# A decoder layer on eight cores: the order of first transfers, modulation blocks, output weights and output tiles

### What does this kernel compute?

```python
def reference(...):
    sh1, sc1, g1, sh2, sc2, g2 = split(c @ w_ada + b_ada, 6)      # 6 x 1024 columns, a row per sequence
    h = x * (1 + sc1) + sh1
    p = h @ w_in                      # fox q,k,v, forget logits; diff q,k,v; gates A and B (D_IN = 5128)
    oa = fox_attention(...)           # 8 heads x 64, causal, forgetting bias from a cumulative sum
    ob = diff_attention(...)          # 4 heads, two maps, V of 128, headwise RMS norm
    # the samples attend over 16 pages of 128 past tokens each, found by page_table
    m = sigmoid(ga) * (oa @ w_branch_a) + sigmoid(gb) * (ob @ w_branch_b)
    x = layer_norm(ALPHA * x + g1 * (m @ w_out))
    h = x * (1 + sc2) + sh2
    f = (silu(h @ w_ffn_gate) * (h @ w_ffn_up)) @ w_ffn_down      # D_FF = 2816
    return layer_norm(ALPHA * x + g2 * f)     # and the new keys, values and log forgets
```

### What was edited?

- SyncE's first transfers: the conditions, then the column biases b_adaT (before: last of the constants), then the first input tiles; x in eight slots instead of four; the samples' input moves into two page slots, so that the r4 region is free for them. The lambda constants and their exponential come after the second chunk of h.
- The 16 ada items: 4 stay in the first stretch, 4 in the second (12 before), 8 go to branch B's first half; the bias rows have four slots, three items ahead, and the sum is written in place.
- w_out is loaded once into page slots 4, 5, 6 and 0 when their last pages are read, in place of weight slots; the rows g1, ln1 gain and bias, sc2 and sh2 are loaded when the samples' last unit is done; the units are spread over a stretch that ends 22 us (of the plan's own estimate) earlier.
- Output items 10 to 17 (the last two hold only what is left of the tiles before them) alternate with the first eight feed-forward blocks; the samples' tail follows blocks 8 to 15 (before 1 to 8); the down weights are ordered one every 3 us (plan time) after block 15 instead of all at block 10.

```diff
@@ make_plan @@
-    second = project("KB", 0, range(4)) + ada[4:8] + project("VB", 0, range(4)) + ada[8:12] + project("QB", 0, range(4)) + ada[12:]
+    second = project("KB", 0, range(4)) + ada[4:6] + project("VB", 0, range(4)) + ada[6:8] + project("QB", 0, range(4))
-    plan += attention(1, 0, range(4), project("KB", 1, range(4)) + project("VB", 1, range(4)) + project("QB", 1, (0, 1)))
+    plan += attention(1, 0, range(4), ada[8:10] + project("KB", 1, range(4)) + ada[10:13] + project("VB", 1, range(4)) + ada[13:] + project("QB", 1, (0, 1)))
...
-    plan += [("out", t) for t in range(18)]
+    plan += [("out", t) for t in range(10)]
     for hf in range(2):
-        plan += [("gu", hf, f) for f in range(FC)]
+        for f in range(FC):
+            plan += [("gu", hf, f)] + ([("out", 10 + f)] if hf == 0 and f < 8 else [])
@@ with_pages @@
-    t0, t1 = at[plan.index(FIRST_UNIT)] + 8, at[plan.index(LAST_UNIT)]
+    t0, t1 = at[plan.index(FIRST_UNIT)] + 8, at[plan.index(LAST_UNIT)] - 22
...
-        if x[0] == "gu" and x[1] == 0 and x[2] >= 1 and x[2] <= 8:
-            out.append(("tail", x[2] - 1))
+        if x[0] == "gu" and x[1] == 0 and x[2] >= 8 and x[2] <= 15:
+            out.append(("tail", x[2] - 8))
@@ ORDER @@
-        ORDER.append((F0[10], 3, ("WD", x)))
+        ORDER.append((F0[15] + 1 + 3 * x, 3, ("WD", x)))
+    for n in range(4):
+        ORDER.append((uv[62] + 1 if n < 3 else uv[63] + 1, 3, ("WO", n)))
@@ buffers @@
-        mrow = [r1d[0:NR, 3072 + i * 256:3328 + i * 256] for i in range(2)]
-        badab = [r1d[0:NR, 3584 + i * 256:3840 + i * 256] for i in range(2)]
+        badab = [r1d[0:NR, 3072 + i * 256:3328 + i * 256] for i in range(4)]
-        xin = [r4f[:, i * 512:(i + 1) * 512] for i in range(4)]
+        xin = [r4f[:, i * 512:(i + 1) * 512] for i in range(8)]
+        g1b, Gb, Bb = (page[i].bitcast(F32) for i in range(1, 4))
+        WO_SLOT = (4, 5, 6, 0)
@@ rows, VectorE @@
-                if b >= 10:
-                    dve.wait_ge(mod_out[b % 2], b - 2)
-                dve.tensor_tensor(out=mrow[b % 2], in0=ps("rows", b)[0:NR, 0:256], in1=badab[b % 2], op=ALU.add).then_inc(*by_dve.up("rows", b))
+                dve.tensor_tensor(out=badab[b % 4], in0=ps("rows", b)[0:NR, 0:256], in1=badab[b % 4], op=ALU.add).then_inc(*by_dve.up("rows", b))
@@ GpSimd @@
+            def load_out(n):
+                pool.wait_ge(filled, "page", max(p for p in range(256) if pslot(p) == WO_SLOT[n]))
+                pool.dma_start(out=page[WO_SLOT[n]], in_=block("WO", n)).then_inc(*wo_got[n].up("all", by=16))
@@ selected, SyncE @@
+                if b == 15:
+                    sp.wait_ge(filled, "page", 255)
+                    sp.wait_ge(filled, "v", len(STEPS) - 1)
+                    for i in range(20, 24):
+                        sp.wait_ge(mod_out[i % 4], i)
+                    for dst, src in ((g1b, mod[0:1, G1:G1 + D]), (Gb, ln1g), (Bb, ln1b), (sc2b, mod[0:1, SC2:SC2 + D]), (sh2b, mod[0:1, SH2:SH2 + D])):
+                        sp.dma_start(out=dst, in_=every_row(src)).then_inc(*bc_got.up("all", by=16))
@@ row_bias, SyncE @@
-                if b >= 10:
-                    sp.wait_ge(by_dve, "rows", b - 2)
+                if b >= 12:
+                    sp.wait_ge(mod_out[b % 4], b - 4)
...
-                    for b in (8, 9) if x[1] == 8 else (x[1] + 1,) if x[1] < 23 else ():
+                    for b in range(8, 12) if x[1] == 8 else (x[1] + 3,) if x[1] < 21 else ():
@@ first transfers, SyncE @@
+            sp.dma_start(out=badaT[:, :], in_=b_adaT).then_inc(*bt_got.up("all", by=16))
+            load_xT(0)
+            sp.dma_start(out=xsn, in_=xsT.rearrange("(k p) t -> p k t", p=128)).then_inc(*xs_got.up("xsT", by=16))
             sp.dma_start(out=idx[:, :], in_=every_row(pt)).then_inc(*ptabs.up("pt", by=16))
...
-            sp.dma_start(out=xsn, in_=xsT.rearrange("(k p) t -> p k t", p=128)).then_inc(*xs_got.up("xsT", by=16))
+            load_xT(1)
             for dst, src in ((bfb[:, :], b_forget), (gsub[:, :], subln), (lamv[0], lq1), (lamv[1], lk1), (lamv[2], lq2), (lamv[3], lk2)):
                 sp.dma_start(out=dst, in_=every_row(src)).then_inc(*consts.up("all", by=16))
-            sp.dma_start(out=badaT[:, :], in_=b_adaT).then_inc(*consts.up("all", by=16))
```

More of the change, by code:

```diff
@@ L266, in blocks @@
         return [("AB", x[1] // 2, x[2] >= 2)]
-    if kind == "out" and x[1] < 16:
-        return [("WO", n) for n in range(4)]
     if kind == "gu":
@@ L272, in blocks @@
         return [("ABs", x[1] - 2)]
-    if kind == "tail" and x[1] == 6:
-        return [("WOs", n) for n in range(4)]
     return []
@@ L510, in build_program @@
         xt = [r3f[:, i * 1024:(i + 1) * 1024] for i in range(4)]
-        g1b, Gb, Bb, sc2b = (r3f[:, 4096 + i * 1024:5120 + i * 1024] for i in range(4))
+        sc2b, sh2b = (r4f[:, i * 1024:(i + 1) * 1024] for i in range(2))
         h2bs = r3[:, 2 * 7168:2 * 7168 + 1024]; ltmps = [r3f[:, 6144 + i * 512:6656 + i * 512] for i in range(2)]; htmps = r3f[:, 5120:6144]
@@ L538, in build_program @@
         oAs = rp[:, o:o + 1024]; sqs = rp[:, o + 1024:o + 2048].bitcast(F32)
+        g1b, Gb, Bb = (page[i].bitcast(F32) for i in range(1, 4))
+        WO_SLOT = (4, 5, 6, 0)
+        wo = [page[i].rearrange("p (k n) -> p k n", n=512) for i in WO_SLOT]
         wd = rp[:, 0:FC * 1024].rearrange("p (f d) -> p f d", d=1024)
@@ L561, in build_program @@
         y_out = [Count(nc, f"y_stored{i}") for i in range(3)]; ys_out = Count(nc, "ys_stored"); xs2_got = Count(nc, "xs_landed")
-        every = [filled, by_act, by_dve, by_pool, *w_got, *page_got, wd_got, consts, conds, ptabs, wfa_got, lg_got, *x_got, xs_got, *st_out,
+        every = [filled, by_act, by_dve, by_pool, *w_got, *page_got, wd_got, *wo_got, consts, bt_got, conds, ptabs, wfa_got, lg_got, *x_got, xs_got, *st_out,
                  lf_out, *ba_got, *mod_out, o_got, *g_out, g_back, *xt_got, *z_out, bc_got, bc2_got, bcs_got, bcf_got, *zt_got, *y_out,
@@ L743, in tail @@
                     for h in range(2):
-                        ws = [w512("WOs", 2 * h + i) for i in range(2)]
+                        ws = [wo[2 * h + i] for i in range(2)]
                         p_ = fill(by_dve, "out", S, h)
@@ L835, in outproj @@
                     for h in range(2):
-                        ws = [w512("WO", 2 * h + i) for i in range(2)]
+                        ws = [wo[2 * h + i] for i in range(2)]
+                        for i in range(2):
+                            pe.wait_ge(wo_got[2 * h + i], "all")
                         if h == 0:
@@ L898, in h_by_features @@
                     i = c * 8 + k
-                    act.wait_ge(x_got[i % 4], c, k)
-                    act.activation(out=hT[:, k, c * 512:(c + 1) * 512], in_=xin[i % 4], func=AF.Identity, bias=modT[:, SH1 + k, 0:1],
+                    act.wait_ge(x_got[i % 8], c, k)
+                    act.activation(out=hT[:, k, c * 512:(c + 1) * 512], in_=xin[i % 8], func=AF.Identity, bias=modT[:, SH1 + k, 0:1],
                                    scale=modT[:, SC1 + k, 0:1]).then_inc(*by_act.up("hT", c, k))
@@ L1043, in act_program @@
                 if x[0] == "pj" and x[1] == "QB" and x[2] >= 2 and x[3] != S and not free_q:
-                    act.wait_ge(mod_out[0], 22)
-                    act.wait_ge(mod_out[1], 23)
+                    for b in range(20, 24):
+                        act.wait_ge(mod_out[b % 4], b)
                     free_q = True
@@ L1048, in act_program @@
                     work[x[0]](*x[1:])
+                if x == ("h", 1):
+                    act.wait_ge(by_dve, "lam_sum")
+                    act.activation(out=small[:, 2:4], in_=small[:, 0:2], func=AF.Exp).then_inc(*by_act.up("lam_exp"))
         def dve_program(dve):
@@ L1459, in dve_program @@
             dve.tensor_copy(out=tri_b[:], in_=tri_f[:]).then_inc(*by_dve.up("tri_b"))
+            dve.wait_ge(filled, "modT")
+            dve.wait_ge(bt_got, "all")
+            dve.tensor_tensor(out=modT[:, :, :], in0=ps("modT")[:, 0:16 * NR].rearrange("p (i r) -> p i r", r=NR),
+                              in1=badaT[:, :].unsqueeze(2).to_broadcast([128, 16, NR]), op=ALU.add).then_inc(*by_dve.up("mod_sum"))
+            own()
+            dve.tensor_scalar_add(out=modT[:, 8:16, :], in0=modT[:, 8:16, :], scalar1=1.0).then_inc(*by_dve.up("modT"))
+            dve.wait_ge(xs_got, "xsT")
+            own()
+            four = lambda ap: ap.rearrange("p k (b q) -> p k b q", q=8)
+            row = lambda i: modT[:, i:i + 8, 1:NR].unsqueeze(3).to_broadcast([128, 8, 16, 8])
+            dve.tensor_tensor(out=four(xst), in0=four(xsn), in1=row(SC1), op=ALU.mult).then_inc(*by_dve.up("hTs0"))
+            own()
+            dve.tensor_tensor(out=four(hTs), in0=four(xst), in1=row(SH1), op=ALU.add).then_inc(*by_dve.up("hTs"))
             dve.wait_ge(consts, "all")
@@ L1477, in dve_program @@
```

(26 more changed lines are left out.)

24 lines of the change are left out of this document (9 added, 15 removed).

### What did one profiled run look like?

How to read it: one execution, slowest core, us unless ns; L and a number is a source line. 1 busy time by engine, 2 the same in 40 slices (tenths; PEclk the granted TensorE clock), 3 DMA queues, 4 the chain that set the end, 5 groups by cost and what they waited for, 6 DMA issues and landing times.

```text
span 2115.2 us, 32068 instructions; the slowest of 8 cores (2057.1 to 2115.2 us)
## 1 busy us (share of the span) xinstructions
PE 1606.0 (76%) x11334; PEld 790.9 (37%) x11334; DVE 772.1 (37%) x1880; ACT 663.1 (31%) x1140; POOL 330.1 (16%) x423
## 2 busy tenths in 40 slices
PE   0687865656577888877888877775569979999996
PEld 0343532334233344323433333332224434455542
DVE  0233311211114433253332332227864216822277
ACT  0435743434333445433433321112231211211111
POOL 2001222222221222212222222210001200000000
PEclk9978977877875777657998889887989999999998
DMA  9558697979795678756997889964458972343112
GB/s 156 161 129 139 120 168 130 171 119 177 124 159 115 131 137 161 119 97 122 153 171 140 153 138 175 162 124 153 139 153 156 198 141 61 113 92 66 30 60 100
DMA packets 95915, 281.01 MB, mean 133 GB/s; under 512 B 12400, under 2 KB 26128, under 8 KB 95760
## 3 DMA queue, kind: packets, MB, share of 16 engines
q0 software_dynamic: 56448, 205.04, 58.0%
q1 hardware_dynamic: 39312, 73.93, 11.1%
HBM read 445.32 MB, written 36.52 MB: 228 GB/s over the span
## 4 chain that ended last, share of the span: by engine, by line
PE 54%; DMA 18%; DVE 12%; issue 6%; ACT 4%; another core or an unknown queue 3%; SPq 2%; DVEq 1%; POOL 0%; ACTq 0%; POOLq 0%
PE ps L599 36%; DMA rp<-cpool,idx 8%; PE ps L759 6%; PE ps L779 5%; DMA r<-b_ada 3%; PE ps L704 3%; DMA wr<-wall 3%; PE ps L693 2%; DMA r<-xpT 2%; ACT r L986 2%; DVE bnst L1156 1%; SPq L1749 1%; DMA badaT<-b_adaT 1%; DVE r L1174 1%
## 5 line engine op out<-in xcount | busy, mean ns | idle before, releaser
L599 PE MATMUL ps<-r,wr 128*128 128x512 bf16 (+1 forms) x3360 | 749.8, 375 | 116.8 <-DVE r L1491 26.5
L599 PEld LDWEIGHTS ps<-r,wr 128*128 128x128 bf16 x3360 | 289.9, 102 | 467.3 <-issue 241.5
L1574 POOL DMA_INDIRECT rp<-cpool,idx x256 | 246.5, 963 | 851.8 <-PE ps L705 775.2
L986 ACT ACTIVATE r<-ps,biasD 128x512 bf16<-128x512 f32 (+1 forms) x320 | 195.0, 623 | 346.1 <-PE ps L759 279.0
L986 ACT ACTIVATE r<-ps,biasF 128x512 bf16<-128x512 f32 (+3 forms) x320 | 181.5, 624 | 260.4 <-PE ps L759 189.0
L759 PE MATMUL ps<-r 64*128 64x512 bf16 (+3 forms) x640 | 218.4, 415 | 56.3 <-ACT r L986 44.0
L779 PE MATMUL ps<-r 128*128 128x65 bf16 (+1 forms) x2176 | 213.2, 233 | 58.0 <-DVE r L1296 22.2
L779 PEld LDWEIGHTS ps<-r 128*128 128x128 bf16 x2176 | 154.5, 111 | 184.5 <-issue 146.3
L1599 POOL DMA_DIRECT2D wr<-wall x122 | 67.9, 564 | 756.9 <-PE ps L599 563.6
L599 PE MATMUL ps<-wr,r 128*128 128x256 bf16 (+1 forms) x800 | 157.6, 348 | 10.1 <-DMA wr<-wall 5.0
L1409 DVE TENSOR_TENSOR r<-ps,r 128x512 bf16<-128x512 f32 x88 | 60.5, 691 | 252.4 <-PE ps L599 241.6
(11 more groups left out here) (196 smaller groups left out, 1154.1 us busy)
## 6 DMA issues: line engine op xcount, KB each, us to landing
wr<-wall POOLq DMA_DIRECT2D x122, 512.0 KB
r<-xpT SPq DMA_DIRECT2D x32, 256.0 KB, 4.6
r<-xp SPq DMA_DIRECT2D x16, 512.0 KB, 4.3
zkeep<-r SPq DMA_DIRECT2D x16, 512.0 KB, 3.6
r<-zkeep SPq DMA_DIRECT2D x16, 512.0 KB, 3.9
yp<-r SPq DMA_DIRECT2D x16, 512.0 KB, 2.7
rp<-wall POOLq DMA_DIRECT2D x11, 512.0 KB, 28.3
kfp<-r SPq DMA_DIRECT2D x16, 256.0 KB
```

The lines of the kernel that those rows point to most:

```text
L599: ins = pe.matmul(out, lhsT=l, rhs=r, start=(first and i == 0), stop=(last and i == len(pairs) - 1))
L986: act.activation(out=PT[s % NPT][:, j0 * 128:512], in_=ps("e", s)[:, 0:(4 - j0) * 128], func=AF.Exp, bias=b, scale=1.0).then_inc(*by_act.u ...
L1574: return pool.indirect_dma_start(out=out, out_offset=None, in_=table, in_offset=bass.IndirectOffsetOnAxis(ap=index, axis=0))
```

### How fast was the old version?

| | |
|---|---|
| measured | 2137.51 us median of 3 (2133.12 to 2139.52) |
| profiled execution | 2116.74 us, span 2115.2 us of its slowest core, core 3 (cores 2057.1 to 2115.2) |
| busy share of the span | TensorE 76%, VectorE 37%, ScalarE 31%, GpSimd 16% |
| granted TensorE clock, mean of core 3 | 0.843 |
| transfers | pages and weights (issued by GpSimd) 58.0% of 16 engines' span, those of SyncE 11.1% |
| chain that ended last | TensorE 54%, DMA 18%, VectorE 12%, issue 6%, ScalarE 4% |

### What happened to the run time?

The kernel now needs 3.9% less time.

| | before | after |
|---|---|---|
| measured median | 2135.32 us (2122.74 to 2139.52, 4 runs) | 2070.37 us (2045.23 to 2120.61, 4 runs) |
| ratio | | 0.9608, 95% interval 0.9523 to 0.9693 |
| profiled execution | 2116.74 us, cores 2057.1 to 2115.2 | 2049.8 us, cores 1980.1 to 2048.3 |
| core 3, span and mean granted clock | 2115.2 us, 0.843 | 2045.9 us, 0.862 |

The kernel is faster by about 4%.

The account below looks back on a forecast made before the run. No single engine was taken to bound the kernel, TensorE being busy 76% of the span. Terms of 22, 32, 12 and 22 us sum to 88, some 20 given back: 2070 us forecast, range 2035 to 2105 us.

Parts of the forecast that it names:

- The start: Up to the first projections: early column biases, inputs behind them and eight slots bring these from 77 to near 52 us; 22 us.
- The modulation rows: Waits for b_ada rows, VectorE 54.8 us, TensorE 27.6 behind: three rows ahead, only the first wait should stay; 32 us.
- mere relief: In the modulation rows' stretch, transfer engines 91% busy: moving eight weight blocks out relieves page gathers; within the 32 us.
- 20 us given back: Taken off the sum: TensorE's granted clock, 0.75 in the attention stretch, together with the transfers, gives back some 20 us.
- worst case: Page gathers, 22 us earlier, become the wait in every stage; kernel ends at 2145 us; chance of slower 0.02.
- The clock: Attention stretch, granted clock 0.75: a fuller TensorE need not finish in proportion; part of some 20 us given back.
- The boundary: Last gate to first output tile: the 11.7 us transfer of modulation rows, issued earlier, goes with the multiplies behind it; 12 us.
- The output tiles: Eight feed-forward blocks fill TensorE's 38 idle us per ten tiles, about 30 us; in-order latencies take part; 22 us.

### Why the forecast time held though most of its steps missed

**What made the kernel faster.** Two things make up most of the 67 us by which the mean core got faster (2088.0 to 2021.0 us). The first is moving eight weight blocks of w_ada out of branch A, a stretch whose time is set by the bytes that it fetches. It is worth 25 us net: with the blocks put back alone, branch A took 469.6 us instead of 426.1 and branch B 597.1 instead of 615.5. The second is the order of the end, 27 us: with all output tiles ahead of the feed-forward blocks, the samples' tail and the down weights at their old places, the stretch from the first stored tile to the first result took 335.2 us, and 308.3 in the new order. By the traces about 15 of these 27 us come from the blocks between the tiles, and about 12 from a wait for weights behind eleven down blocks issued at once; the three were put back together, so this split is read and not tried. The start gave 11 us (157.1 to 146.1 us to the first exponential; no run undid it), and the page units ending earlier about 6, hardly more than such kernels differ by themselves.

**The start, forecast 22 us, measured 11.** The prediction put the first projections before the change at 77 us, took the late column biases and the eight prompt tiles for what held them, and expected them at 52 us. The reading was wrong: 77 us is a later place in the chain, and the projections started at 63.0 us, mean of the cores. The biases did go off the path, and the projections start at 63.5 us as before. The step that failed is the next wait: the work on the samples comes first in the plan, and their input, now issued behind eight prompt tiles, lands 55 us after its issue. The 11 us lie behind the first projections, and which of the moves at the start gave them was not tried. Projections at 43.3 us, reached by fetching the samples' input first, moved the first exponential by 0.9 us only; TensorE then waits for the next tiles of h (15.9 us in one wait on core 4), while transfers are busy 94 to 96% of the first 65 us (core 3 after the change). The Trainium skill, "DMA: Bandwidth & Descriptors", section "Queues, rings and completion order", says that an engine's descriptors are taken in ring order within a queue and that the engine goes round between queues. The trace agrees: with the same bytes behind fewer others in the queue of SyncE the landing fell from 55.3 to 29.4 us.

**The modulation rows, forecast 32 us, had the wrong cause.** The prediction read 54.8 us of VectorE's waits and 27.6 us of TensorE's behind them as what fetching the rows three ahead would remove. The waits did shrink: with the rows one ahead again and all else kept, VectorE waited 31.7 us for them, mean of the cores, and TensorE 10.7 behind it, and with three ahead 16.3 and 3.4. The time did not: branch A took 424.5 us with one ahead and 426.1 with three, on the same chip. With three ahead and the eight blocks in their old places it took 469.6 us, against 473.3 before the change. One thing that the prediction left out works against the look-ahead: with the sums stored from the same slots, SyncE waits for each store to land before it fetches the next row, 96.1 us in all, mean of the cores. What shortened branch A was what the prediction had as a mere relief: eight weight blocks fewer in a stretch bound by bytes. With the eight blocks in their old places, a cut of their transfers to an eighth, with all products and rows kept, took 28.7 of the 43 us away and TensorE's idle time from 150.6 to 117.6 us; the rest is TensorE's own work. A wait for a small row in a full queue was here a symptom of that queue. The Trainium skill, "DMA: Bandwidth & Descriptors", section "Issuing engines are not separate DMA queues", says that transfers issued by different engines share the same 16 DMA engines and interleave. The trace agrees: on core 3 before the change SyncE's small rows waited about 20 us to land in a branch A in which those engines were 86% busy, mostly with what GpSimd had issued.

**The other side of it was missed.** The moved blocks cost branch B 18 us, and the page units drawn closer another 14 (601.7 us with the units spread as before, 615.5 drawn closer). Together these are 32 of the 40 us by which branch B grew. The prediction had 20 us given back, and named as its worst case that page gathers would become the wait. That did happen, as a part and not as a whole: TensorE's waits for pages in branch B rose from 11.7 to 38.1 us, mean of the cores.

**The clock gave nothing back.** The prediction reckoned that at the low granted clock of the attention stretch a fuller TensorE need not finish in proportion, and gave some of the gain back for it. On core 3 the clock was 0.79 in branch A before and 0.81 after, in branch B 0.76 and 0.78, and in the output tiles it rose from 0.83 to 0.91. What was given back in branch B was twice the forecast's 20 us: of the 40 us, mean of the cores, 26 are idle time of TensorE, as much as its waits for pages grew, and 14 are more work of its own.

**The boundary, forecast 12 us, measured about 8.** Between the last gate and the first residual stood 21.0 us of chain before (1419.19 to 1440.23) and 13.0 after (1386.96 to 1399.91), on core 3. The fetch of the modulation rows is gone, but the one of the first x tiles, which was hidden behind it, takes 10.5 us. And the gain hangs on the pages ending early: with the units spread as before, the gates took 210.1 us, as long as in the kernel before (208.1), since a fetch of the row vectors of 19.5 us ended last. The gates' other 14 us are page units moved into the two attention branches, which paid 14 and 6 us for them.

**The output tiles, forecast 22 us, measured 27 alone and 32 in the whole change, partly for another reason.** The prediction let feed-forward blocks fill the time in which TensorE waits for VectorE's layer norms. That much was right: VectorE was busy 68 of 79 us there and TensorE 41, and the blocks did go into its idle time. But it took the idle time of ten tiles for eight blocks, while only the last six of the 16 tiles have blocks among them: the ten ahead of them still leave TensorE 32 of 71 us idle on core 3. With the blocks among them the idle time over the tiles fell by 8 us (51.0 to 42.6), and TensorE's work in the whole stretch took 5 us less, with the granted clock over the tiles at 0.90 on core 4 instead of 0.82. Together with a microsecond or two elsewhere that is 15 us, less than the 22. The other 12 are the wait for weights behind the down blocks, 14.5 us with the old order and 2.6 with the new one, a term that the prediction put at nothing.

That 2070 us met a median of 2070.37 so closely is luck, as the four executions lie between 2045 and 2121 us. The forecast's terms were 22 at the start, 32 for the modulation rows, 12 at the boundary, 22 for the output tiles and 20 given back, 68 in all. Measured by stretches the mean core gained 11 to the first exponential, 42 in branch A, 23 in the gates and 32 in the output stretch, and gave 40 back in branch B: 67, with 1 lost in the rest. The sum came out because these misses cancelled.

### What carries over to other kernels?

Before a wait for a small transfer is priced as a gain, look at the bytes of its stretch. Here, with the transfer engines 86 to 90% busy, halving the waits for small rows changed nothing, and 3.7 MB taken out gave 28.7 us. Moving bytes pays by the difference in how far the two stretches are bound by them (43 us here, 18 us there). Where one engine paces a stretch and another has half of it idle, put independent work of the second between, and count only the idle time next to which the work really stands: here 48 us of feed-forward work lowered TensorE's idle time over the 16 tiles by 8 us. When an experiment puts several things back, look in its trace for a wait that only one of them explains, as here the 13 us behind the down weights. When a wait ends last, look for the next one that ended just before it, since it takes over most of what is won: 10.5 us of 11.7 at the boundary, and the samples' input at the start.

### What was not expected of the hardware?

Over the output tiles the granted clock of TensorE was higher where it was kept busier: 0.82 over tiles alone, TensorE busy 57% (67.1 of 118.4 us), and 0.90 with feed-forward blocks among them, busy 74% (115.2 of 156.7). It is no rule for the whole kernel: in branch B TensorE was busy 81% and the clock was 0.79 (core 4 with one row ahead). A transfer of 512 KB issued at 6.8 us, with eight of 256 KB ahead of it in its queue and weights in the other, took 55.3 us to land; issued at 2.2 us, ahead of the eight, it took 29.4 us. A weight block of 512 KB issued right behind eleven others took 40 us to land. Four kernels that do not differ up to the first exponential reached it at 139.9 to 142.6 us on one chip, and the changed kernel, the same up to there, at 146.0 us on another.
